# w_down narrowed to bf16 in DRAM during the middle tiles, and the pool_p store moved behind the seam

## The edit

Each of the 32 quarters of w_down is now copied once from DRAM to DRAM with a cast, four in each of tiles 3 to 10, on GpSimd's queue; the loads around the seam read this bf16 copy, on the same queue and at the same places of the program. The last 15 columns of the pooling input are copied by GpSimd to a small buffer of their own in tile 13 and stored from there behind the first stage; the first of the direct squares waits for that copy in place of the store.

```diff
@@ -175,6 +175,7 @@
     x2d = nc.dram_tensor("x2d", [17 * 128, D], F32, kind="Internal").ap()
     aTd = nc.dram_tensor("aTd", [16, 128, 32, 128], BF16, kind="Internal").ap()
     aTs = nc.dram_tensor("aTs", [128, 32, 64], BF16, kind="Internal").ap()
+    wdb = nc.dram_tensor("wdb", [8, 128, 4096], BF16, kind="Internal").ap()
     rowsd = nc.dram_tensor("rowsd", [17, 4, 4, 128], F32, kind="Internal").ap()
 
     with ExitStack() as es:
@@ -230,6 +231,7 @@
         numC = sb("numC", [128, 4, 64]); Zs = sb("Zs", [128, 4, 64], BF16); ogs = sb("ogs", [64, 512])
         colS = sb("colS", [80, 12]); colSw = sb("colSw", [64, 20]); C0b = sb("C0b", [128, 8, 128], BF16); numX = sb("numX", [64, 4, 128], at=off["C0b"])
         xn2Ts = sb("xn2Ts", [128, 8, 64], BF16)
+        ptail = sb("ptail", [128, 4, 15], at=off["ogs"])
         mix_base = base[0]
         xnT = [sb("xnT%d" % i, [128, 8, 128], BF16) for i in range(2)]
         qT = [sb("qT%d" % i, [128, 4, 128], BF16) for i in range(2)]
@@ -1210,7 +1212,7 @@
                 i, half = stored_with(m)
                 a = ast[RING[i]] if m < UP_P7 else None
                 if m == UP_P7:
-                    ve.wait_ge(S('pool_p'), 16)
+                    ve.wait_ge(S('ptail'), 1)
                     ve.wait_ge(S('ast5_out'), 16 * uses(5, 60))
                 if half == 0 and m < UP_P7 and uses(RING[i], i):
                     ve.wait_ge(S('ast%d_out' % RING[i]), 16 * uses(RING[i], i))
@@ -1508,13 +1510,20 @@
             def up_block(i):
                 weights(wup[i][:].rearrange("p k c -> p (k c)"), w_up_d[i], 'w_up%d' % i)
 
+            def w_down_narrow(t, r):
+
+                if 3 <= t < 11:
+                    ge.dma_start(out=wdb[t - 3, :, r * D:(r + 1) * D], in_=w_dn_d[t - 3, :, r * D:(r + 1) * D]).then_inc(S('wdb%d' % (t - 3)), 16)
+
             def w_down_quarters(q0, q1):
 
                 for q in range(q0, q1):
                     u, r = q // 4, q % 4
                     if q >= 2:
                         ge.wait_ge(S('u_filled'), M_FIRST[(NT - 2, 'g')] + 1 + 6 * (q - 2) // 5)
-                    weights(wdn[u][:, r, :], w_dn_d[u, :, r * D:(r + 1) * D], 'w_dn%d' % u)
+                    if r == 0:
+                        ge.wait_ge(S('wdb%d' % u), 64)
+                    ge.dma_start(out=wdn[u][:, r, :], in_=wdb[u, :, r * D:(r + 1) * D]).then_inc(S('w_dn%d' % u), 16)
 
             def window_sums(t):
                 U = utile[t % 2]
@@ -1610,8 +1619,10 @@
                         n = NA[('c0', e - 1)]
                         ge.wait_ge(S('a%d_filled' % (n % 2)), n // 2 + 1)
                     ge.dma_start(out=C0b[:], in_=sC[:, 8 * e:8 * e + 8, :]).then_inc(S('c0b'), 16)
+                w_down_narrow(t, 0)
                 if t + 1 < NT:
                     window_sums(t + 1)
+                w_down_narrow(t, 1)
                 if t + 2 < NT:
                     context(t + 2)
                 if t == NT - 2:
@@ -1619,6 +1630,7 @@
                 if t + 1 < NT:
                     mask(t + 1)
                     queries(t + 1)
+                w_down_narrow(t, 2)
                 if t == 0:
                     ge.wait_ge(S('us_copy'), 1)
                     ge.wait_ge(S('spool_in'), 16)
@@ -1631,6 +1643,7 @@
                     head_gains(SAMP, 3)
                 if t + 2 < NT:
                     head_gains(t + 2, t + 4)
+                w_down_narrow(t, 3)
                 if t == 1:
                     ge.wait_ge(S('samp'), SD['zs3'])
                     n = NA[('o', SAMP)]
@@ -1646,6 +1659,10 @@
                     up_block(3)
                     up_block(4)
                 if t == NT - 3:
+                    n = NA[('u', NT - 1)]
+                    ge.wait_ge(S('a%d_drained' % (n % 2)), n // 2 + 1)
+                    ge.wait_ge(S('samp'), SD['mh3'])
+                    ge.tensor_copy(out=ptail[:], in_=utile[(NT - 1) % 2][:, :, 128:143]).then_inc(S('ptail'), 1)
                     n = NA[('o', NT - 1)]
                     ge.wait_ge(S('a%d_filled' % (n % 2)), n // 2 + 1)
                     w_down_quarters(0, 2)
@@ -1752,7 +1769,6 @@
                     rb_in(t + 1)
                 if t == S_SLOT + 1:
                     x2_store(SAMP)
-                    dma(pool_p, utile[(NT - 1) % 2][:, :, 128:143], 'pool_p')
                 if t == 15:
                     x2_free(16)
                     x2_load(2)
@@ -1805,6 +1821,8 @@
             while stored < 60:
                 a_store(stored)
                 stored += 1
+            sy.wait_ge(S('ptail'), 1)
+            dma(pool_p, ptail[:], 'pool_p')
             sy.wait_ge(S('u_filled'), U_ALL)
             dma(gfB[:], norm_f.partition_broadcast(128), 'gfB_in')
             for e in range(3):
```

## The program it belongs to

```python
def channel_mixer(x, g, w_up, w_down):      # w_up 1024x4096, w_down 4096x1024, f32 inputs
    a = jnp.square(jax.nn.relu(jnp.einsum('btd,df->btf', rmsnorm(x, g), w_up)))
    return jnp.einsum('btf,fd->btd', a, w_down)

# block(): x + mixer, x + channel_mixer; also returned:
u_ext[:, -POOL_CTX:]                        # pool_p: the last 15 rows of the pooling input
```

## Where the time went without the edit

| what | value |
|---|---|
| time, median of 3 | 819.17 us |
| span of the profiled execution, slowest core | 823.4 us |
| spans of the 8 cores in it | 810.9 to 823.4 us |
| TensorE (PE) busy | 756.7 us, 92% |
| VectorE, ScalarE, GpSimd busy | 49%, 44%, 21% |
| chain that ended last | PE 81%, DMA 6%, issue 5%, DVE 5%, ACT 3% |
| DRAM read, written by the core | 93.38 MB, 36.70 MB |

### One profiled run, no edit

One profiled execution on the slowest core, in us unless ns is written; L12 is line 12 of the kernel. 1 busy time (PEld: TensorE's weight loads), 2 busy tenths in 40 slices (PEclk: granted clock), 3 DMA queues, 4 the chain that ended last, 5 costly groups with the idle time before them and its releaser, 6 DMA issues.

```text
span 823.4 us, 19376 instructions; the slowest of 8 cores (810.9 to 823.4 us)
## 1 busy us (share of the span) xinstructions
PE 756.7 (92%) x6859; PEld 525.9 (64%) x6859; DVE 403.7 (49%) x902; ACT 358.5 (44%) x885; POOL 175.8 (21%) x228
## 2 busy tenths in 40 slices
PE   2887879999999999999999999689999999989997
PEld 2674667787787787786787677578544444464443
DVE  1667565575685675674666663533222424222212
ACT  4266555756656656656657464233101101001102
POOL 4057242123124124023023042112101101000000
PEclk9999899999999999999999999799999999999999
DMA  9998997242242242241232269979353765553511
GB/s 161 166 194 172 161 170 144 76 109 65 71 125 66 66 129 66 67 125 57 66 105 67 40 119 156 174 119 186 113 175 130 224 236 194 203 206 115 186 45 51
DMA packets 65693, 104.99 MB, mean 128 GB/s; under 512 B 23216, under 2 KB 38512, under 8 KB 63808
## 3 DMA queue, kind: packets, MB, share of 16 engines
q1 hardware_dynamic: 51344, 77.06, 30.6%
q0 software_dynamic: 13824, 26.35, 22.8%
q10 hardware_dynamic: 432, 0.35, 0.1%
HBM read 93.38 MB, written 36.70 MB: 158 GB/s over the span
## 4 chain that ended last, share of the span: by engine, by line
PE 81%; DMA 6%; issue 5%; DVE 5%; ACT 3%; DVEq 0%; ACTq 0%; POOL 0%; SPq 0%; POOLq 0%
PE B L698 27%; PE B L374 24%; PE B L347 9%; PE B L500 7%; PE B L358 7%; DMA aTd<-ast 4%; DMA wk<-w_in 2%; PE B L328 1%; PE B L381 1%; PE B L671 1%; PE B L336 1%; ACT Dt L712 1%; PE B L663 1%; PE B L414 1%; ACT rr L712 0%
## 5 line engine op out<-in xcount | busy, mean ns | idle before, releaser
L374 PE MATMUL B<-xn2T,wup 128*128 128x256 bf16 x2048 | 241.6, 275 | 9.5 <-ACT rr L712 6.6
L374 PEld LDWEIGHTS B<-xn2T,wup 128*128 128x128 bf16 x2048 | 198.0, 99 | 40.1 <-issue 13.0
L698 PE MATMUL B<-wdn,aTl 128*128 128x512 bf16 x1024 | 222.7, 379 | 0.0
L698 PEld LDWEIGHTS B<-wdn,aTl 128*128 128x128 bf16 x1024 | 99.6, 98 | 119.2
L1044 DVE TENSOR_TENSOR ast<-rr 128x512 bf16<-128x512 f32 x116 | 97.2, 844 | 126.0 <-ACT rr L712 112.8
L712 ACT ACTIVATE rr<-B 128x512 f32<-128x512 f32 x132 | 78.1, 595 | 123.8 <-PE B L374 108.7
L1044 DVE TENSOR_TENSOR xt<-xt,B 128x512 f32<-128x512 f32 (+1 forms) x68 | 46.5, 686 | 172.2 <-PE B L698 139.0
L712 ACT ACTIVATE junk<-xt 128x1024 bf16<-128x1024 f32 (+2 forms) x18 | 18.2, 1009 | 210.6 <-DVE xt L1044 210.6
L500 PE MATMUL B<-w_out_sb,mixT 128*128 128x512 bf16 (+1 forms) x272 | 61.6, 379 | 5.7 <-issue 2.6
L1500 POOL TENSOR_SCALAR_AFFINE_SELECT Dt<-Dt 128x512 f32<-128x512 f32 x16 | 10.6, 660 | 229.2 <-ACT Dt L712 209.6
L500 PEld LDWEIGHTS B<-w_out_sb,mixT 128*128 128x128 bf16 (+1 forms) x272 | 25.6, 98 | 40.3 <-issue 12.5
(11 more groups left out here) (232 smaller groups left out, 933.2 us busy)
## 6 DMA issues: line engine op xcount, KB each, us to landing
aTd<-ast SPq DMA_DIRECT2D x56, 256.0 KB, 2.8
aTl<-aTd SPq DMA_DIRECT2D x14, 1024.0 KB, 6.5
xt<-xp SPq DMA_DIRECT2D x16, 512.0 KB, 5.5
wup<-w_up POOLq DMA_DIRECT2D x8, 1024.0 KB, 22.0
wdn<-w_down POOLq DMA_DIRECT2D x32, 256.0 KB, 7.9
yp<-xt SPq DMA_DIRECT2D x15, 512.0 KB, 5.4
x2d<-xt SPq DMA_DIRECT2D x14, 512.0 KB, 2.9
xt<-x2d SPq DMA_DIRECT2D x14, 512.0 KB, 8.3
```

Source lines behind the costliest of these rows:

```text
L374: ins = te.matmul(b[:, hf * 256:(hf + 1) * 256], lhsT=wup[f // 4][:, k, (f % 4) * 128:(f % 4 + 1) * 128], rhs=xn2T[g % 2][:, k, :], start= ...
L698: ins = te.matmul(b[0:rows_, :], lhsT=av[:, f, 0:rows_], rhs=wdn[f // 4][:, f % 4, half * 512:(half + 1) * 512], start=f == 0, stop=f == 31)
```

## Measured

New time over old: 1.064, so slower.

The changed kernel took 874.81 us (median of 5) against 819.26 us. The ratio is 1.064, with a 95% interval of 1.061 to 1.068: slower by 6.4%, where 810 us was forecast.

What follows compares the result with a forecast made beforehand. The prediction took TensorE to bound the kernel, with a stall ahead of the seam. From 819.2 us it took 15.6 for the seam, added 3 as remainder and 3 for issues and later stores: 809.6, forecast as 810 us, range 804 to 816.5.

Steps and rivals of the forecast that it cites:

- Room in the middle: Tiles 3 to 10: 60 us of added copies raise a DMA share of 0.31 by about 0.25, leaving room; about 3 us lost.
- The way to the other side: Middle tiles: casts delay stores and row broadcasts, stalling TensorE 2.5 us in each of eight; 825 us; chance of slower 0.04.
- The return of 12.6 us at the seam: Ahead of the seam: bf16 loads let the store land in a few microseconds; most of 15.6 us returns, less 3 us.
- GpSimd's extra issues: In the middle tiles: 32 more issues on GpSimd, together with somewhat later stores, should cost about 3 us.

## Review

### Why the prediction was wrong

The prediction forecast 810 us; the kernel took 874.81 us, 6.4% more than before.

**The main cause.** The four f32 to bf16 copies of a tile were issued around its end. There six up-projections fall within some 13 us, and their squares go through two buffers, so the next square needs its buffer's store back within a few microseconds. The copies brought the 16 DMA engines to a share of 0.73 to 1.05 at that moment, and the store took 8.7 to 15.8 us in each of the eight tiles. On the slowest core VectorE waited 63.3 us for it in all, with inputs of TensorE's next matmuls (the next tile's score products, or the transposed input of the up-projections) queued behind, and TensorE waited 51.3 us for those. Without the copies the kernel took 815.8 us, so they cost 59 us, 7.4 a tile. Moved into the body of the same tiles, bytes unchanged, they cost nothing that shows: 815.3 us with all four back to back. With two of the four left at the end it took 837.1 us.

**Room in the middle: the step that failed.** The prediction added 0.25 to a DMA share of 0.31 over the middle, which makes 0.56, took that as room, and allowed 3 us for slower stores and more issues. That term came to 59 us. The average was right: with the copies in the body the share is 0.53 and TensorE is busy 269.45 of 280 us, against 269.55 before. What is wrong is to judge by it. The copies were not spread over 230 us; the diff put them at places of GpSimd's program that run within 12 us, and the share in the 14 us from 212 us on was 0.73 to 1.05. GpSimd's timeline of one middle tile of the kernel before would have shown where they fall:

```profile
218.58 0.63 POOL L1500 TENSOR_SCALAR_AFFINE_SELECT Dt<-Dt 128x512 f32<-128x512 f32 x1 [17.89 <-ACT Dt L712]
219.61 1.16 POOL L1503 TENSOR_TENSOR qs<-qT,RB 128x512 bf16<-128x512 bf16 x1 [0.40 <-ACT dec L712]
225.54 1.27 POOL L1503 TENSOR_TENSOR og<-og,hgB 128x512 f32<-128x512 f32 x1 [4.77 <-ACT og L712]
226.76 0.59 POOL L1612 DMA_DIRECT2D C0b<-sC  x1
227.37 1.14 POOL L1503 TENSOR_TENSOR Wa<-utile 128x568 f32<-128x568 f32 x1
```

It has no work for 17.89 us in the body of a tile, and at its end the mask (Dt), the scaled queries (qs), the head gains (og), the C0b load and the window sums (Wa) follow within some 10 us, which is where the new copies were put.

**The way to the other side was the right mechanism at a third of its size.** The prediction named delayed stores in each of eight tiles, beside delayed row broadcasts, and priced them at 2.5 us a tile and 825 us in all; to any time slower by over 0.5% it gave a chance of 0.04. The copies cost 7.4 us a tile, and it was the stores that were waited for. A warning stood in its own first row: ahead of the seam the same kind of store had already taken 29.57 us beside loads with a cast, and in that kernel VectorE had waited 13.1 us for stores. The prediction used that row as a reason why the seam would gain, and not as the price of the same collision elsewhere.

**The stall also took the clock.** Over 120 to 480 us, which holds all eight tiles that copy, the granted clock was 0.92, where without the copies it was 1.00; it fell from 2.4 GHz to 1.2 GHz (0.50) in or right after each of TensorE's eight pauses. A mean of 0.92 between the levels 1.0 and 0.5 is 360 x 0.08 / 0.5 = 58 us at the lower level, some of them inside the pauses. TensorE's idle time in this stretch was 61.5 us, against 13.6 us without the copies. That makes 48 of the 59 us; the other 11 us fit the slower clock, an estimate by difference, as no run separates the two.

**The return of 12.6 us at the seam: right in kind, too large.** The prediction took the 15.6 us that TensorE lost ahead of the seam, less 3. With the loads around the seam in bf16 and no copies, TensorE was busy 97.85 to 98.27 of the 100 us ahead of the second stage on all eight cores (88.00 to 96.86 before), and the store no longer held the chain. But the time fell by 4.8 us only, from 820.6 to 815.8. The 15.6 us were read on the slowest core of one profiled execution, with a span of 823.4 us where the median time was 819.2; the other seven cores were idle for less there, and once the worst is cured another core is the slowest, in that run one that had fallen behind in the first 120 us. What of the 4.8 us belongs to the moved pool_p store was not tried.

**GpSimd's extra issues.** They were part of the 3 us allowed, and cost nothing that shows. With each copy cut to 16 columns at the same places the kernel took 815.1 us, no more than without copies.

### What to carry to other kernels

A DMA share averaged over tens of microseconds does not show whether a transfer fits: find where in the tile the queue's program will really issue it, and which transfer there has a waiter and how much slack. Put a background copy into the stretch where the buffers' stores have time, by a wait on the critical engine's progress, and not just where the issuing engine's program has a convenient line. For a kernel timed by its slowest core, size a stall's return against all the cores of several executions and not on the worst core of one.

### What the runs showed of the hardware

A packet of the casting queue held a DMA engine for 0.257 us and one of the store queue for 0.051 us (218 to 226 us of the changed kernel), so a store landed late although its own queue took only 19% of the engines. With copies of 16 columns the casting queue sent as many packets, but took 10.2% of the engines in 120 to 480 us and not 29.1%, and the loss was gone: it goes with the time that the packets hold the engines, and not with their number. The median landing time hid it: 2.5 us before and 3.7 us in the changed kernel for the stores of 120 to 480 us, while the one store a tile that mattered took up to 15.8 us; with two copies at the end the median was higher, 4.6 us, and the kernel 38 us faster. And engines filled by four casts back to back, a share of 0.73 to 0.93 over 15 us, cost TensorE nothing where no one waited for a store.
